# Tile evacuation three k-tiles later, entry copies moved up, and seven k-tiles ahead of the l2 spreads in a two-layer recurrent decoder step

### What is the reference?

```python
def _token_mixers(h, ...):
    proj = h @ w_in
    cols = _split_cols(proj)
    ...                                    # width-4 causal convolution of q, k, v
    qkv = jax.nn.silu(conv)
    q_a = _l2norm(_heads(qkv[..., :MIX_K], HEAD_K)) * HEAD_K ** -0.5
    k_a = _l2norm(_heads(qkv[..., MIX_K:2 * MIX_K], HEAD_K))
    v_a = _heads(qkv[..., 2 * MIX_K:], HEAD_V)
    ...
    o_a, new_gdn = _gated_delta_chunked(q_a, k_a, v_a, g_a, beta, s_gdn)   # mixer A
    q_b = _rope(_heads(cols['ret_q'], HEAD_K), pos)                        # mixer B
    ...
    o_b, new_ret = _retention_chunked(q_b, k_b, v_b, log_gamma, s_ret)
    o_c, new_hg = _hgrn2_chunked(q_c, k_c, v_c, log_f, s_hg)               # mixer C
    branch = jnp.einsum('blnv,nvd->blnd', stack(o_a, o_b, o_c), w_branch)
    gates = jax.nn.sigmoid(cols['merge'])
    return jnp.sum(gates * branch, axis=2) @ w_out, ...
```

### What was edited?

It has three parts. DVE's and ACT's feeds of stream tiles lose three k-tiles at the start (`BEHIND`), and again after each drain, so each `fill` there evacuates what PE had completed three k-tiles earlier than the same `fill` on PE; a drain catches up. All three engines' fill ahead of the l2 spreads goes from four to seven k-tiles. In DVE's program the delta mixer's entry copies come ahead of its first fill.

```diff
--- before.py
+++ after.py
@@ -38,6 +38,7 @@
 SUMS_FILL = (2, 4, 6)
 ROOT_FILL = (7, 6, 5)
 GATE_TURN = 11
+BEHIND = 3
 PLAIN_PAIRS = (3, 0)
 
 
@@ -283,7 +284,7 @@
 class Feed:
 
     def __init__(self, first):
-        self.tile, self.step = first, 0
+        self.tile, self.step, self.behind = first, 0, BEHIND
 
     def take(self, n, limit):
 
@@ -294,6 +295,16 @@
             if self.step == len(TILES[self.tile][2]):
                 self.tile, self.step = self.tile + 1, 0
             yield at
+
+    def later(self, n, limit):
+
+        if n < 10 ** 6:
+            kept = min(n, self.behind)
+            self.behind -= kept
+            n -= kept
+        else:
+            self.behind = BEHIND
+        return self.whole(n, limit)
 
     def whole(self, n, limit):
 
@@ -1249,7 +1260,7 @@
                     if n == GATE_TURN:
                         k.next(sig("gate_rows_ready"))
                         per_head(3, lambda c: pe.transpose(B[:, 3, c * P:(c + 1) * P], ROW[:, cols(c)], ident))
-                fill(4, RG_END)
+                fill(7, RG_END)
                 ada_join(ADA_LOTS - 1)
                 pe.wait_ge(sig("ada_lot_joined"), ADA_LOTS)
                 pe.nop().then_inc(full[2], 1)
@@ -1670,7 +1681,7 @@
                 feed = Feed(CONV_END)
 
                 def fill(n, limit):
-                    for tile in feed.whole(n, limit):
+                    for tile in feed.later(n, limit):
                         evacuate(tile)
 
                 def drain(limit):
@@ -2017,9 +2028,9 @@
                     update_state(lambda h: EGE[:, c % 2, h:h + 1], c, b0 + 1)
 
                 def gdn():
-                    fill(5, RG_END)
                     dve.wait_ge(sig("conv_slot_free"), NCQ)
                     start_branch((GQ, GK, GV))
+                    fill(5, RG_END)
                     for chunks in PAIRS:
                         if chunks[0] == 0:
                             for c in chunks:
```

### What does the profiler show before the change?

The page is one execution under the profiler, slowest core; times in us unless marked ns, Lnnn a source line. Parts: engine busy times, 40 slices in busy tenths (PEclk is TensorE's granted clock), DMA queues, the critical chain, the costliest instruction groups (busy, mean ns, idle before and its releaser), DMA issues. The chain is left out here.

```text
span 2559.3 us, 49399 instructions
## 1 busy us (share of the span) xinstructions
PE 2438.8 (95%) x20246; PEld 2339.8 (91%) x20246; DVE 1183.8 (46%) x1875; ACT 694.0 (27%) x1318; POOL 1411.7 (55%) x1140
## 2 busy tenths in 40 slices
PE   5989999999999999999989899999999998999998
PEld 4879898999998989999978799889999998999998
DVE  4654423232643566356256634241518434762652
ACT  3431222121012145145134222221210212550541
POOL 2552334467546835755855433446674576457565
PEclk8998999999999999999999899999999999999999
DMA  8730112422412723333265201142233242223322
GB/s 322 263 116 26 34 38 64 115 71 88 123 54 75 260 95 99 87 96 110 84 229 194 78 30 34 42 124 67 75 114 85 63 147 75 87 89 101 101 88 84
DMA packets 167056, 263.91 MB, mean 103 GB/s; under 512 B 14128, under 2 KB 83376, under 8 KB 165040
## 3 DMA queue, kind: packets, MB, share of 16 engines
q1 hardware_dynamic: 166832, 260.75, 31.8%
HBM read 239.52 MB, written 21.17 MB: 102 GB/s over the span
## 5 line engine op out<-in xcount | busy, mean ns | idle before, releaser
L958 PE MATMUL gemm_psum<-h_hi_lo,w_hi_lo 128*128 128x272 f32 x8352 | 1157.3, 295 | 27.4 <-DVE h_hi_lo L1570 23.5
L958 PEld LDWEIGHTS gemm_psum<-h_hi_lo,w_hi_lo 128*128 128x128 f32 x8352 | 1089.4, 193 | 62.6 <-issue 55.9
L635 POOL TENSOR_TENSOR w_hi_lo<-w_raw,consts 128x512 fp32r<-128x512 f32 (+1 forms) x476 | 516.7, 1086 | 814.4 <-PE gemm_psum L958 745.5
L626 POOL TENSOR_TENSOR w_hi_lo<-w_raw,w_hi_lo 128x512 fp32r<-128x512 f32 x546 | 736.5, 1349 | 187.7 <-ACT w_hi_lo L2365 150.4
L2365 ACT ACTIVATE tiles<-gemm_psum 128x544 f32<-128x544 f32 (+2 forms) x264 | 137.7, 525 | 683.5 <-PE gemm_psum L958 595.1
L958 PE MATMUL gemm_psum<-ffn_hi_lo,w_hi_lo 128*128 128x272 f32 x2112 | 265.6, 288 | 0.0
L958 PEld LDWEIGHTS gemm_psum<-ffn_hi_lo,w_hi_lo 128*128 128x128 f32 x2112 | 264.7, 188 | 0.8 <-POOL w_hi_lo L626 0.8
L988 PE MATMUL gemm_psum<-h_sums_hi_lo,w_hi_lo 128*128 128x272 f32 x1824 | 247.9, 288 | 0.0
L988 PEld LDWEIGHTS gemm_psum<-h_sums_hi_lo,w_hi_lo 128*128 128x128 f32 x1824 | 236.4, 188 | 0.0
L988 PE MATMUL gemm_psum<-h_hi_lo,w_hi_lo 128*128 128x272 f32 x1368 | 190.9, 289 | 0.0
L988 PEld LDWEIGHTS gemm_psum<-h_hi_lo,w_hi_lo 128*128 128x128 f32 x1368 | 179.2, 188 | 0.3
(11 more groups left out here) (271 smaller groups left out, 2588.9 us busy)
## 6 DMA issues: line engine op xcount, KB each, us to landing
tiles<-in_w_ada SPq DMA_DIRECT2D x64, 512.0 KB, 4.6
w_raw<-in_w_merge SPq DMA_DIRECT2D x96, 256.0 KB, 2.6
w_raw<-in_w_gu SPq DMA_DIRECT2D x96, 256.0 KB, 2.9
tiles<-in_w_gu SPq DMA_DIRECT2D x80, 256.0 KB, 3.0
w_raw<-in_w_first SPq DMA_DIRECT2D x68, 256.0 KB, 5.0
w_raw<-in_w_ret SPq DMA_DIRECT2D x64, 256.0 KB, 2.6
w_raw<-in_w_hg SPq DMA_DIRECT2D x64, 256.0 KB, 2.6
w_raw<-in_w_dn SPq DMA_DIRECT2D x64, 256.0 KB, 2.6
```

What stands on the lines that cost most here:

```text
L626: eng.tensor_tensor(lo_of(n), src, hi_of(n).bitcast(F32), ALU.subtract).then_inc(ready[n % SLOTS], 1)
L635: pool.tensor_tensor(hi_of(n), src, ones[:, 0:1].broadcast_to([P, words]), ALU.mult).then_inc(hi_done[n % SLOTS], 1)
L958: mm = pe.matmul(GP[:, 2 * SIDE[tile] + h, 0:HALF], whl[:, n % SLOTS, a, j * P:(j + 1) * P], rhs[:, b, step, h * HALF:(h + 1) * HALF], sta ...
```

### How fast was the old version?

| what | value |
|---|---|
| time, median of 3 runs | 2561.98 us (2561.36 to 2570.58) |
| profiled execution: time, span | 2561.08 us, 2559.3 us |
| PE busy | 2438.8 us, 95% of the span |
| DVE, ACT busy | 1183.8 us (46%), 694.0 us (27%) |
| PE busy and mean granted clock, 160 to 260 us (entry in layer 0) | 85.86 of 100 us, 0.90 |
| the same, 1390 to 1490 us (entry in layer 1) | 87.26 of 100 us, 0.90 |
| PE's longest wait for the spreads, layer 0, layer 1 | 3.90 us, 3.49 us |

### What was predicted before the run?

TensorE, busy 95% of the span, was taken to bound the kernel. Waits of 7.7 us plus 2.5 us of clock, offset by about 1 us, made about 9 us a layer, 18 in all; forecast 2545 us, range 2536 to 2557.

### Did it help?

Run time went down by 1.3%.

The changed kernel takes 2530.77 us (median of 3 runs, 2526.26 to 2538.34) against 2561.98 us: the ratio is 0.9874, with a 95% interval of 0.9844 to 0.9905. That is 31.2 us less, where 17 us were forecast. The profiled execution took 2530.77 us, its span 2528.9 us. Lines of the changed file stand 11 higher than before from L958 on (L958 is now L969, L1054 is L1065, L1113 is L1124, L1817 is L1828).

The account below looks back on a forecast made before the run.

Parts of the forecast that it names:

- the entry's waits: Delta mixer entry, once a layer: TensorE's waits before the spreads and transposes should go, 7.7 us a layer.
- the 3.90 us wait for the spreads: Layer 0's delta mixer entry, waiting for VectorE's last convolution: three more k-tiles fill about 2.6 us of it.
- the 4.08 us wait of the mixer's first transposes: Delta mixer entry: with copies first and tiles read three k-tiles later, the whole wait should go, 4.1 us a layer.
- 1 us of small waits: Between the l2 spreads at the delta mixer's entry: about 1 us of smaller waits should go.
- an offset of 1 us: First inversion levels: part of the regained clock time turns into waits on VectorE's and ScalarE's chain; about 1 us offset.
- The feared cost: Retention and HGRN2 mixers: one k-tile of buffer slack, TensorE waits some 1 us at a score of places; about 2567 us.
- the clock term: Twelve matmuls and sixteen transposes after the entry's two waits run at lower clock; about 2.5 us should come back.

### Why was the prediction right in direction and half the size?

The main cause of the 31.2 us is shown by the two traces: TensorE stood idle for 21.5 us less in the delta mixers, the first recurrent mixer of each layer (55.1 to 33.6 us), and the same matmuls took 11.8 us less there (603.2 to 591.4 us) because the clock fell less often behind the waits and thin stretches that were left. Leaving parts of the change out shows that 16 to 22 us of the first came in every variant tried, and the second only where the lag and the seven k-tiles stood together, and there not in every execution.

- Right: TensorE bounds the kernel, and the entry's waits go. The forecast added three k-tiles into the 3.90 us wait for the spreads, the small matmuls that spread the l2 norms over the partitions (2.6 us), the 4.08 us wait of the mixer's first transposes, and 1 us of small waits: 7.7 us a layer. In layer 0 they came to 2.24, 4.08 and 0.78 us, 7.1 in all. With four k-tiles put back the 3.90 us wait was there again.
- Right in part: the forecast has the transposes waiting since VectorE (DVE) stood behind ScalarE for a rope tile before it copied the sample columns. With the copies alone put back, the transposes waited 2.69 us in each layer and the kernel took 2537.1 us. With the lag alone they did not wait, as no tile ended for DVE in that fill, and there moving the copies changed nothing (2548.8 against 2548.6 us). The forecast also missed that the copies themselves were slow: 1.62 us before and 2.48 with them put back, against 0.50 in the changed kernel, so 1.1 of the 4.08 us and 2.0 of the 2.69 us were theirs and not the tile's. The Trainium skill (TensorE: Matmul & The Clock Gate, Architectural detail: the array is 16× 32×32, not 1× 128×128) calls ScalarE and VectorE strict first-in, first-out. The rows agree: in the kernel before, the copies began at 190.19 us, right behind the rope tile's last operation.
- Missing term: the sum ended at the mixer's entry. In layer 0 waits of 1.40, 0.50, 1.43 and 1.56 us further on went as well, and about 1.0 us of new or longer ones came, so idle time fell by 11.0 us there and by 10.5 in layer 1, where 7.7 were forecast. That is 6.1 us of the error. The wait of 1.56 us went in every variant tried, with the lag or without it; so did that of 1.40 us, though with the lag alone one of 1.42 us, and without the lag one of 1.05, came a step later. The one of 1.43 us came back wherever four k-tiles stood ahead of the spreads.
- Mis-sized term: the clock. The forecast took 2.5 us a layer as coming back, less an offset of 1 us that would turn into waits at the first inversion level; the clock gave 7.2 us in layer 0 and 4.6 in layer 1, 8.8 us more in all than 1.5 a layer (the waits at that level grew by 0.4 us in layer 0). Its 2.5 us are what one row of matmuls behind each of the two waits had lost, 1.32 and 1.17 us. In layer 0, 4.1 us came back right behind them, since the low clock also held in the spreads and in the twelve matmuls behind the transposes. Another 1.0 us came back behind matmuls with four rows and 1.7 us behind 32 matmuls of 16 columns, where no wait stood right ahead.
- The feared cost did not come: the stretch from the retention mixer's sample transposes to the spreads after HGRN2 took 299.1 us before and 298.6 after in layer 0, and 299.1 and 298.5 in layer 1, so three k-tiles of lag left the tile buffers slack enough.
- The lower end of the range, 2536 us, stood too high because the clock term was taken from two gaps. Runs of the changed kernel alone spread from 2526.3 us at a mean granted clock of 0.982 to 2538.3 at 0.977, so a term of this kind needs several microseconds on either side.

What the clock gave is only partly the change's own. Delayed by 2 to 10 us with every order kept, the changed kernel's delta mixers took 599 to 602 us of busy time in the profiled executions, not 591, 1 to 4 us less than before the change; in the medians, less the delay, it still took 2529 to 2534 us against 2544 to 2548 us without the lag. What was lost lies in layer 0, where the delayed kernels have as much busy time (303.5 to 306.1 us) as those without the lag (303.9 to 305.3); in layer 1 the lag keeps 295 to 297 us against 301 to 303 at every delay tried. The Trainium skill (TensorE: Matmul & The Clock Gate, What's actually happening) says that the chip's watch on activity runs free and is not reset when a kernel starts; that one and the same wait of 1.66 us cost the clock in the delayed kernel and not in the other agrees with it. Why the lag keeps the clock in layer 1 at each of the moments tried, with the same order on TensorE and the same idle time, stays open, and so does the rest of the 10 to 19 us between the medians, of which layer 1 shows 6 to 7.

### What carries over to other kernels?

Where one engine must never stand still, try letting the engines that empty its buffers read a tile some steps after it is done, as far as the buffers allow: alone this took 16.0 of 55.1 us of idle time here, some of it in places that nobody listed. It is not the only way, since the other two parts of the change without it took 21.8 us. Sum such a change over every wait of the same kind in the trace, not only at the place it was made for. Then compare busy time as well as idle time stage by stage: with equal idle time (33.3 and 33.6 us) the profiled executions of two kernels here differed by 17 us of busy time for the same matmuls. Profile more than one moment before a rule is made of such a difference.

### What was not expected of the hardware?

- TensorE's granted clock fell to its lower level without any wait ahead: after 32 matmuls of 16 columns twelve large ones took 3.07 us instead of 1.75, in the kernel without the lag, and after matmuls with four rows 3.09 us with four k-tiles ahead. The same sequence kept its clock in the changed kernel.
- The same three copies of 128x128 on VectorE took 0.50 us in the changed kernel, 1.62 in the one before and 2.48 with the copies back, alike in both layers. In the two slow cases GpSimd was running a product of 128x544 when they began (1.89 and 1.86 us long in layer 0), and they ended 0.2 to 0.4 us after one of its operations; in the changed kernel and in the kernels without the lag, with four k-tiles ahead and with the lag alone, GpSimd stood still when they began, and they took 0.50 us. No run moved the GpSimd operation alone, so the cause is not shown.
